# The prompt's compression in four steps of the pages' pipeline, and another order in three openings

### Which function is being tuned?

```python
def _compress(x, pe, w, n_blk):
    b = x.shape[0]
    c = x[:, :(n_blk + 1) * CMP_STRIDE].reshape(b, n_blk + 1, CMP_STRIDE, x.shape[2], x.shape[3])
    first = jnp.einsum('bcjgd,jde->bcge', c + pe[:CMP_STRIDE, None, :], w[:CMP_STRIDE])
    second = jnp.einsum('bcjgd,jde->bcge', c + pe[CMP_STRIDE:, None, :], w[CMP_STRIDE:])
    return first[:, :n_blk] + second[:, 1:]

def _cmp_branch(q, k_full, v_full, q_pos, pe, w):
    n_blk = k_full.shape[1] // CMP_STRIDE - 1
    kc = _compress(k_full, pe[0], w[0], n_blk)
    vc = _compress(v_full, pe[1], w[1], n_blk)
    s = jnp.einsum('btgrd,bngd->btgrn', q, kc).astype(jnp.float32) * HEAD_DIM ** -0.5
...
    o = jnp.einsum('btgrn,bngd->btgrd', p.astype(vc.dtype), vc)
    return o, p
...
    new_rows = jnp.stack([k_c, v_c, k_s, v_s], 2)
    full = new_rows if past is None else jnp.concatenate([past, new_rows], 1)
    o_c, p_c = _cmp_branch(q, full[:, :, 0], full[:, :, 1], pos, cmp_pe, cmp_w)
...
    o = gates[..., 0:1] * o_c + gates[..., 1:2] * o_s + gates[..., 2:3] * o_w
...
        h = _rmsnorm(x, g[0])
...
            out, rows, wb = _nsa_mixer(h, pos, nsa_w_in[a], nsa_cmp_pe[a], nsa_cmp_w[a], nsa_w_o[a], past, wbuf)
...
        x = x + _rmsnorm(out, g[1])
        h = _rmsnorm(x, g[2])
        out, fb = _conv_ffn(h, ffn_w_up[i], ffn_conv_w[i], ffn_conv_b[i], ffn_w_down[i],
                            state_ffn_conv[i] if sample else None)
```

### What does the change do?

The prompt's chunks become steps 32 to 35 of the pages' pipeline. Each of the four transposes four taps into one bank, has them copied by the same two copies per engine as a pages' step, and makes four products; the additions of the four kv heads become one. The remaining eight query heads are turned two per step, and VectorE's subtractions for keys and heads come one step later than ScalarE's casts. In attention's opening ScalarE spreads and places the compressed values, VectorE starts the sample and the compressed branch's softmax inside the first head's loop, and the sample's values go through bank 6. In the projection the position rows are turned after two tiles of the first group. In the front the convolution's rows are turned ahead of the fourth and fifth tile, and the first two weight blocks are cast before the tiles.

```diff
                                            block_lo(core, 2 * g + k // 4, 256)[:, k % 4, :]), True, True)
                             if t in (1, 3):
                                 last.then_inc(ready, 1)
-                            if t == 1 and not (type(n) is int and n == 0):
-                                sum_quarters(n - 1, 1 - g)
+                            if t == 1:
+                                if type(n) is int and n == 0:
+                                    bias.turn(pe)
+                                else:
+                                    sum_quarters(n - 1, 1 - g)
                         quarters(g)
-                bias.turn(pe)
                 run(pe, groups // 2, body)
                 pe.wait_ge(whole, groups - 1)
                 bias.project(pe)
...
+    def __init__(self, core, cmp, taps, units, chunks, chunks_in, pairs, second):
+        self.core, self.cmp, self.taps, self.units, self.pairs, self.second = core, cmp, taps, units, pairs, second
+        self.chunks, self.chunks_in = chunks, chunks_in
         self.steps = len(units) * 16
-        self.n = tiles * parts // 2
-        self.c = 8 if tiles == 2 else 32
-        self.adds = 8 if tiles == 2 else 4
-        self.pairs, self.second = pairs, second
         self.turned, self.moved_act, self.moved_dve, self.summed, self.shifted, self.combined, self.biased = (
-            core.sig(group + n) for n in ("taps_turned", "taps_moved_act", "taps_moved_dve", "chunks_summed",
...
         pe.wait_ge(c.moved_dve, since(2 * (q - DEEP + 1)))
-        for w in range(c.tiles):
-            for u in range(2):
-                last = pe.transpose(ps[:, q % DEEP, (2 * w + u) * n:(2 * w + u + 1) * n],
-                                    tile(kv, w, j)[:, u * P:(u + 1) * P],
-                                    core.ident[p0(kv):p0(kv) + n, p0(kv):p0(kv) + n])
+        if q < c.steps:
+            tile, landed, _, _ = c.units[q // 16]
+            kv, j = q // 8 % 2, q % 8
+            if q % 16 == 0:
+                for signal, value in landed:
+                    pe.wait_ge(signal, value)
+            for w in range(2):
+                for u in range(2):
+                    last = pe.transpose(ps[:, q % DEEP, (2 * w + u) * P:(2 * w + u + 1) * P],
+                                        tile(kv, w, j)[:, u * P:(u + 1) * P], core.ident)
+        else:
+            kv, j0 = (q - c.steps) // 2, (q - c.steps) % 2 * 4
+            rows = slice(kv * 64, kv * 64 + 64)
+            if q == c.steps:
+                pe.wait_ge(c.chunks_in, 32)
+            for j in range(4):
+                for u in range(2):
+                    last = pe.transpose(ps[:, q % DEEP, (2 * j + u) * 64:(2 * j + u + 1) * 64],
+                                        c.chunks[rows, j0 + j, u * P:(u + 1) * P], core.ident[rows, rows])
         last.then_inc(c.turned, 1)
     turn(0)
     turn(1)
-    for q in range(c.steps):
-        if q + 2 < c.steps:
+    for q in range(c.steps + c.PROMPT):
+        if q + 2 < c.steps + c.PROMPT:
             turn(q + 2)
         between(q)
-        kv, j, s = q // 8 % 2, q % 8, q // 8
-        if j == 0:
-            pe.wait_ge(c.combined, since(c.adds * (s - 1)))
-            if prior and s < 2:
-                pe.wait_ge(prior.combined, prior.adds * (prior.steps // 8 - 1 + s))
-        pe.wait_ge(c.moved_act, 2 * q + 2)
-        pe.wait_ge(c.moved_dve, 2 * q + 2)
-        moving = c.pairs[:, q % DEEP, :].rearrange("p (w e r) -> p e w r", w=c.tiles, e=4 * c.c)
-        pe.matmul(ps[:, 4 + s % 2, 0:4 * c.n], c.taps.both(kv, j), moving, start=(j == 0), stop=(j == 7)
-                  ).then_inc(c.summed, 1)
+        if q < c.steps:
+            kv, j, s = q // 8 % 2, q % 8, q // 8
+            if j == 0:
+                pe.wait_ge(c.combined, since(8 * (s - 1)))
+            pe.wait_ge(c.moved_act, 2 * q + 2)
+            pe.wait_ge(c.moved_dve, 2 * q + 2)
+            moving = c.pairs[:, q % DEEP, :].rearrange("p (w e r) -> p e w r", w=2, e=32)
+            last = pe.matmul(ps[:, 4 + s % 2, :], c.taps.both(kv, j), moving, start=(j == 0), stop=(j == 7))
+        else:
+            kv, j0 = (q - c.steps) // 2, (q - c.steps) % 2 * 4
+            if j0 == 0:
+                pe.wait_ge(c.combined, 8 * (c.steps // 8 - 1 + kv))
+            pe.wait_ge(c.moved_act, 2 * q + 2)
+            pe.wait_ge(c.moved_dve, 2 * q + 2)
+            for j in range(4):
+                last = pe.matmul(ps[:, 4 + kv, 0:P], c.taps.both(kv, j0 + j), c.pairs[:, q % DEEP, j * P:(j + 1) * P],
+                                 start=(j0 + j == 0), stop=(j0 + j == 7))
+        last.then_inc(c.summed, 1)
 
 
 def compress_move(core, c, eng, copy, q, par, moved):
 
     eng.wait_ge(c.turned, q + 1)
     eng.wait_ge(c.summed, since(q - DEEP + 1))
-    r = c.parts // 2 // c.c
+    blocks, r = (8, 8) if q < c.steps else (32, 1)
     for h in range(2):
         dst = c.pairs[h * DH:(h + 1) * DH, q % DEEP, :].rearrange(
-            "p (wu a c r) -> p wu a c r", a=2, c=c.c, r=r)[:, :, par]
-        src = core.ps[par * DH:(par + 1) * DH, q % DEEP, 0:2 * c.tiles * c.parts].rearrange(
-            "p (wu c h r) -> p wu c h r", c=c.c, h=2, r=r)[:, :, :, h]
+            "p (wu a c r) -> p wu a c r", a=2, c=blocks, r=r)[:, :, par]
+        src = core.ps[par * DH:(par + 1) * DH, q % DEEP, :].rearrange(
+            "p (wu c h r) -> p wu c h r", c=blocks, h=2, r=r)[:, :, :, h]
         copy(dst, src).then_inc(moved, 1)
 
 
...
+        act.wait_ge(c.combined, since(8 * (s - 1)))
+        act.copy(c.second[:, s % 2, :], core.ps[DH:P, 4 + s % 2, :]).then_inc(c.shifted, 1)
+
+    def shift_prompt(kv):
+        act.wait_ge(c.summed, c.steps + 2 * kv + 2)
+        act.wait_ge(c.combined, 8 * (c.steps // 8 - 1 + kv))
+        act.copy(c.second[:, kv, 0:P], core.ps[DH:P, 4 + kv, 0:P]).then_inc(c.shifted, 1)
+    for q in range(c.steps + c.PROMPT):
         compress_move(core, c, act, act.copy, q, 0, c.moved_act)
         if q % 8 == 1 and q > 8:
             shift(q // 8 - 1)
         between(q)
-    shift(c.steps // 8 - 1)
+    for kv in range(2):
+        shift_prompt(kv)
 
 
 def compress_vector(core, c, dve, between):
...
+                              ).then_inc(c.combined, 1)
+        dve.wait_ge(c.combined, (s + 1) * 8)
+        add_bias(s, dest)
+
+    def combine_prompt(kv):
+        dest = (c.cmp.vcT if kv else c.cmp.kcT)[:, DB, :]
+        dve.wait_ge(c.shifted, c.steps // 8 + kv + 1)
+        one, two = (x.rearrange("p (g n) -> p g n", n=32)
+                    for x in (core.ps[0:DH, 4 + kv, 0:P], c.second[:, kv, 0:P]))
+        dve.tensor_tensor(dest.rearrange("p (g n) -> p g n", n=32)[:, :, 0:NBLK], one[:, :, 0:NBLK],
+                          two[:, :, 1:NBLK + 1], ALU.add).then_inc(c.combined, 1)
+        dve.wait_ge(c.combined, c.steps + kv + 1)
+        add_bias(kv, dest)
+    for q in range(c.steps + c.PROMPT):
         compress_move(core, c, dve, dve.tensor_copy, q, 1, c.moved_dve)
         if q % 8 == 1 and q > 8:
             combine(q // 8 - 1)
         between(q)
...
                     for k in range(KD):
                         last = pe.transpose(part(i, 0, k), xtok(i)[0:n, k * P:(k + 1) * P], core.ident[0:n, 0:n])
                     last.then_inc(x_turned, 1)
-                pe.wait_ge(x_taken, 4)
-                pe.wait_ge(rows_in, 96)
-                for l in range(2):
+                def turn_conv(l):
                     for m in range(KF):
                         last = pe.transpose(ps[:, 4 + l, m * 20:m * 20 + 20], conv_rows[:, l, m * P:(m + 1) * P],
                                             core.ident[0:20, 0:20])
                     last.then_inc(ffn_turned, 1)
                 for i in range(NT):
+                    if i > 2:
+                        pe.wait_ge(x_taken, 4)
+                        pe.wait_ge(rows_in, 96)
+                        turn_conv(i - 3)
                     n = n_rows(i)
                     pe.wait_ge(x_gained, i + 1)
                     pe.wait_ge(spread, i + 1)
@@ -829,11 +864,11 @@
                 act.activation(root[:, :], root[:, :], ACT.Ln).then_inc(log, 1)
                 act.wait_ge(log, 1)
                 act.activation(root[:, :], root[:, :], ACT.Exp, scale=-0.5).then_inc(inverse, 1)
+                for k in range(2):
+                    cast_hi(core, act, 0, -1, k, 0)
                 for i in range(NT):
                     act.wait_ge(h_turned, i + 1)
                     act.copy(cols(core.hhi, i), banks(i, 1)).then_inc(h_hi, 1)
-                    if i < 2:
-                        cast_hi(core, act, 0, -1, i, 0)
 
             @block.vector
             def _(dve):
@@ -866,9 +901,10 @@
                                       ).then_inc(h_lo, 1)
                     if i + 2 < NT:
                         spread_root(i + 2)
-                    if i < 2:
-                        dve.wait_ge(ffn_turned, 1 + i)
```

(160 more changed lines are left out.)

1 line of the change is left out of this document (removed).

### What does the profiler show before the change?

One profiled execution on the slowest core, in us unless ns is written; L12 is line 12 of the kernel. 1 busy time (PEld: TensorE's weight loads), 2 busy tenths in 40 slices (PEclk: granted clock), 3 DMA queues, 4 the chain that ended last, 5 costly groups with the idle time before them and its releaser, 6 DMA issues. The chain is left out here.

```text
span 1658.1 us, 33553 instructions
## 1 busy us (share of the span) xinstructions
PE 1544.4 (93%) x13252; PEld 1254.3 (76%) x13268; DVE 776.6 (47%) x1317; ACT 590.2 (36%) x1083; POOL 614.0 (37%) x484
## 2 busy tenths in 40 slices
PE   6999977999997899999999979999797999999997
PEld 5788645777776678888888858878585888888886
DVE  4432676566644566443432270355446644443224
ACT  4232452333332343333321243434334433333121
POOL 1542221111113256555553253321334655455330
PEclk9999996999998999999999999999898999999999
DMA  5641805422134213333433113433121333334311
GB/s 163 154 133 45 213 1 177 153 75 80 52 90 115 64 39 115 101 89 89 125 106 88 52 56 80 142 98 127 55 80 48 102 99 91 101 98 123 88 41 55
DMA packets 222905, 157.66 MB, mean 95 GB/s; under 512 B 8714, under 2 KB 217258, under 8 KB 222466
## 3 DMA queue, kind: packets, MB, share of 16 engines
q1 hardware_dynamic: 220172, 148.34, 30.4%
q0 software_dynamic: 2624, 7.79, 2.0%
HBM read 145.41 MB, written 19.02 MB: 99 GB/s over the span
## 5 line engine op out<-in xcount | busy, mean ns | idle before, releaser
L283 POOL TENSOR_TENSOR wlo<-wst,whi 128x1024 bf16<-128x1024 f32 (+1 forms) x180 | 417.0, 2319 | 453.4 <-ACT whi L272 453.2
L299 PE MATMUL ps<-hhi,whi 128*128 128x272 f16 x1742 | 487.4, 280 | 8.6 <-PEq L185 8.6
L300 PE MATMUL ps<-hlo,whi 128*128 128x272 bf16 x1742 | 487.4, 280 | 0.0
L301 PE MATMUL ps<-hhi,wlo 128*128 128x272 f16 x1742 | 487.3, 280 | 0.0
L272 ACT CAST whi<-wst 128x1024 f16<-128x1024 f32 (+1 forms) x180 | 197.0, 1103 | 188.3 <-PE ps L301 171.8
L299 PEld LDWEIGHTS ps<-hhi,whi 128*128 128x128 f16 x1742 | 170.9, 98 | 42.6 <-issue 9.8
L299 PE MATMUL ps<-g_hi,whi 128*128 128x272 f16 x704 | 196.4, 279 | 0.0
L300 PE MATMUL ps<-g_lo,whi 128*128 128x272 bf16 x704 | 196.4, 279 | 0.0
L301 PE MATMUL ps<-g_hi,wlo 128*128 128x272 f16 x704 | 196.4, 279 | 0.0
L300 PEld LDWEIGHTS ps<-hlo,whi 128*128 128x128 f16 x1742 | 170.9, 98 | 33.7
L301 PEld LDWEIGHTS ps<-hhi,wlo 128*128 128x128 bf16 x1742 | 170.9, 98 | 31.9
(11 more groups left out here) (427 smaller groups left out, 2539.2 us busy)
## 6 DMA issues: line engine op xcount, KB each, us to landing
wst<-in_ffn_w_up SPq DMA_DIRECT2D x88, 512.0 KB, 3.8
wst<-in_ffn_w_down SPq DMA_DIRECT2D x32, 704.0 KB, 4.7
wst<-in_gla_w_in SPq DMA_DIRECT2D x24, 512.0 KB, 3.8
wst<-in_nsa_w_in SPq DMA_DIRECT2D x20, 512.0 KB, 5.4
out_win_s<-in_state_win_kv SPq DMA_DIRECT2D x8, 1016.0 KB, 16.3
chunks_then_keys<-in_cache_nsa_kv POOLq DMA_DIRECT2D x16, 256.0 KB, 3.8
wst<-in_cache_nsa_kv SPq DMA_DIRECT2D x32, 128.0 KB, 2.2
wst<-in_state_win_kv SPq DMA_DIRECT2D x8, 512.0 KB, 4.4
```

What stands on the lines that cost most here:

```text
L283: pool.tensor_tensor(core.wlo[:, k, 0:w], core.wst[:, k, 0:w], core.whi[:, k, 0:w], ALU.subtract).then_inc(core.w_lo, 1)
L299: pe.matmul(out, a_hi, b_hi, start=start and j == 0, stop=False)
L300: pe.matmul(out, a_hi, b_lo, start=False, stop=False)
L301: last = pe.matmul(out, a_lo, b_hi, start=False, stop=stop and j == n - 1)
```

### How fast was the old version?

| | |
|---|---|
| time, median of 3 (lowest to highest) | 1660.14 us (1657.26 to 1660.67) |
| profiled execution: time, span | 1659.97 us, 1658.1 us |
| TensorE (PE) busy | 1544.4 us, 93% |
| VectorE, ScalarE, GpSimd busy | 776.6, 590.2, 614.0 us |
| front | 0 to 42 us |
| projection by tokens | 42 to about 173 us |
| first and last product of the pages' compression | 173.4, 236.3 us |
| first and last product of the prompt's compression | 240.6, 262.0 us |
| the prompt's last combined and biased value | 263.6 us |
| first instructions of attention | 264.4 us |
| granted TensorE clock, 174 to 238, 238 to 264, 264 to 290 us | 1.00, 0.58, 0.76 |
| last large combination on VectorE, from its first addition to its bias | 237.94 to 239.95 us |
| copies of a pages' step on VectorE, two of 64x256 | 0.88 us |
| spreading of the compressed values (line 1443) | 0.79 us |
| transposes of four blocks of a query pair at the high clock, at the low one | 0.66 us, 1.11 us |
| convolution's transposes in the front (44) | 20.19 to 25.07 us |

### What was predicted before the run?

Between 238 and 264 us it took TensorE, VectorE and ScalarE handing small steps to one another as the bound. Terms: compression 12, splits 2, attention's opening 3, projection's opening 2, together 19 us less: 1641 us, range 1633 to 1650.

### Did it help?

New time over old: 0.9944, so faster.

The changed kernel takes 1648.22 us (median of 8 runs, 1647.49 to 1653.23) against 1658.97 us for the kernel before in the same comparison: ratio 0.9944, interval 0.9931 to 0.9956, or about 9 us less by the ratio and 10.7 by the medians. The profiled executions give 1658.1 and 1648.1 us of span.

What follows compares the result with a forecast made beforehand.

Steps and rivals of the forecast that it cites:

- the largest term: Prompt's compression: folding 16 small steps into four cuts the 25.6 us to the end to 13 to 14, 12 us less.
- one term of the wrong sign: Attention's opening: VectorE sheds work ahead of the second head's maxima and TensorE enters less cold, 3 us less.
- Splits one step behind: Pages' steps: later splits take some of TensorE's 7.5 us of waiting for copies, 2 us less.
- Projection's opening and front: Projection: products first replace TensorE's 3.4 us wait for position rows, 2 us less; front: convolution's transposes move, about nothing.
- The other side's mechanism: Four steps at TensorE's low clock, bare last chain, ScalarE delaying first exponentials and front's casts: 1664 us; chance of slower 0.02.
- The bare chain: Four folded steps: the last ScalarE and VectorE chain stands bare, part of the 1664 us case; no size of its own.
- The late first exponential: Attention: ScalarE, now placing the compressed values, delays the first exponentials, part of the 1664 us case; no own size.

### Why was the prediction half right?

The direction and the largest term held; the sum was nearly twice what came. Forecast were 19 us less, 1641 us; measured were 1648.2 us, 10.7 less by the medians. The forecast range reached to 1650 us, so the time lies inside it, but with one term of the wrong sign. The fold of the prompt's compression is the whole of the gain: between the two profiles the stretch from the pages' first product to attention became 12.0 us shorter, 11.1 of it by the fold alone, attention's opening and first head gave 3.9 back, and all else brought 1.9.

- **The main cause of the gain held.** The prompt's compression as four full steps, instead of 16 small ones, was forecast at 12 us. With this fold alone the kernel took 1647.35 us against 1658.85, and the stretch from the pages' first product to attention fell from 90.8 to 79.7 us: 11.1. The prediction puts the cost of the small steps down to engines that hand work to one another. That is only a part of it: in their last 10.4 us TensorE was busy for 9.2 at a granted clock of 0.50, so there the low clock was the limit. With the fold the stretch ran at 0.97 on average instead of 0.88. How much of the 11.1 us came from fewer hand-overs and how much from the clock, no run separates.
- **The step that failed is attention's opening, forecast 3 us faster, in fact 3.9 us slower** (opening and first head together 23.0 us before, 26.9 after). The prediction counted what left VectorE ahead of the second head's maxima, and 0.8 us of it came in the opening itself. It didn't follow the displaced work to its new place. The sums and the scaling of the compressed branch now stand behind the fourth maximum of the next head, and TensorE needs the scaled values before the first head's products. TensorE, at a granted clock of 1.00 instead of 0.65, is ready for them 6.9 us behind the head's cast instead of 9.8; VectorE starts the scaling 9.7 us behind the cast, before 8.9. So TensorE's lead of 2.9 us is lost in a wait of 3.63 us, where the kernel before shows no wait, and then the 40 products of the first head take 8.29 us instead of 4.58. With only the sums and the scaling put back behind the second and third maxima, the kernel took 1641.8 us, and the first head 14.3 us instead of 19.7. So this order is the main cause of the missing half.
- **That the early order lands on the forecast time is in part luck.** Its opening and first head are 1.6 us shorter than in the kernel before (21.4 against 23.0), not the 3 of the forecast; 2.3 of the 17.4 us by which its profile is shorter than that of the kernel before lie behind the first head, and no term of the forecast stands there.
- **The loss in the first head has two parts, and the larger one is clock.** With the late order kept but the wait filled by 16 throw-away products, the 40 products took 4.58 us, the first head 15.7 us instead of 19.7, and the kernel 1645.38 us. So of the 5.4 us between the late order's head (19.7 us) and the early one's (14.3 us), 4.0 came through the low clock that follows the idle stretch, and 1.4 from the lateness as such. In the changed kernel the granted clock is 1.00 in the 4 us of waiting and 0.54 in the 9 us behind. The Trainium skill, on the page "TensorE: Matmul & The Clock Gate" (Part 1: The HAM clock gate), says that idle TensorE falls to half its clock and activity releases it; the traces agree, 8.29 against 4.58 us for the same products.
- **Splits one step behind: forecast 2 us; what they bring hangs on the clock.** TensorE's waits for VectorE in the pages' steps fell, from nine of at most 1.6 us to three of at most 2.2 us. The stretch from the pages' first product to attention took 80.2 us with the splits put back beside the casts, and 79.7 us with the fold alone. In both the granted clock was 0.99 to 1.00 from 174 to 238 us. With the splits behind, it took 76.2 us in the profile of the filled wait, where the clock was 0.99 as well, but 78.8 us in those of the changed kernel and of the one with the sums and the scaling put back, which have the same program up to there, where it was 0.94 and 0.95. So the splits bring 3.5 to 4 us by the one profile with an equal clock, and about 1 us by the two in which the clock fell; that it differs between profiles of the same steps is shown, why is not. The whole kernel with the splits put back took 1654.18 us, 6 us more than the change, with overlapping intervals; 2.7 us of that lie in this stretch and the first two heads, and the rest stays open.
- **Projection's opening and front: forecast 2 us and nothing, and about that came.** From the inverse root of the norm, when the input has landed (22.72 us in the kernel before, 23.46 in the changed one), to the pages' first product it takes 150.9 and 151.0 us in the two profiles with the old order, and 149.1 to 150.0 in the four with the new one: 0.9 to 2.0 us less. The wait of 3.4 us for the transfer of the position rows is gone; 1.37 us at the start of the stage remain.
- **The other side's mechanism was partly there.** The prediction named a TensorE that stays at the low clock in the four steps as the danger, and a last chain of ScalarE and VectorE that stands bare. The clock held in the steps (0.94 from 238 to 252 us) and fell 18 us later, in a place that the prediction had entered as a gain. In the two profiles with the splits beside the casts it did fall within the steps: the third step's eight products took 2.05 and 1.98 us, against 1.13 in the changed kernel. The bare chain came: TensorE idles 3.74 us ahead of attention's first product, 2.15 before the change. The late first exponential did not: it starts 9.0 us behind attention's first instruction, before the change 10.7.

### What carries over to other kernels?

When work is moved off the head of an engine's queue, write down for each moved piece who waits for it, and place it ahead of that consumer: a queue that has become shorter at its head can still deliver one value later, and a consumer that has become faster waits for it all the longer. A short TensorE wait is to be priced with the clock behind it, as here 3.6 us of idleness nearly doubled the next 4.6 us of products. Not every wait has that price: in the same trace 3.44 us of waiting ahead of the third folded step left its eight products at 1.13 us, as fast as the eight without a wait (1.16 us). And many small steps between three engines are worth folding into a few full ones even if no arithmetic is saved: 11 us for the same 32 passes, the clock's part included.

### What did the runs show that was not expected?

- Adding 3.6 us of useless products in a wait took about 3 us off the kernel by the medians (1648.22 to 1645.38 us).
- In the front of the kernel before, a VectorE scaling of 128x128 took 2.12 us while GpSimd ran a subtraction of the first weight block over the same stretch (30.92 us, 2.12 us long); in the changed kernel, where that subtraction is over by then, it takes 0.28 us. The Trainium skill, on "Advanced Engine Details and Errata" (VectorE Performance Modes, Mode Summary), says that VectorE's second port into the on-chip memory is shared with GpSimd, and that GpSimd's instructions and VectorE's two-port ones block one another; these two rows agree, and no run tests it alone.
- The pages' steps and the prompt's four, in the same order, took 78.8 us in one profile and 76.2 in another, with the same waits for VectorE; what differs in the two traces is the granted clock (0.94 and 0.99 from 174 to 238 us).
